# Gates of a hybrid attention layer: the eighth gate pair by Strassen's products too, another order behind attention

### What does this kernel compute?

```python
for l in range(2):
    h = rmsnorm(x, norm_g[l])
    proj = jnp.einsum('bsd,de->bse', h, w_in[l])
    qa, ka, va, za, qb, kb, vb, zb, ga, gb = jnp.split(proj, split_idx, axis=-1)
    ya = chunked_relbias_attention(qa, ka, va, rel_bias[l])
    ya = jnp.einsum('bse,ed->bsd', ya * jax.nn.silu(za), w_a_out[l])
    yb = sliding_window_sink_gqa(rope(qb), rope(kb), vb, sinks[l])
    yb = jnp.einsum('bse,ed->bsd', yb * jax.nn.silu(zb), w_b_out[l])
    merged = jax.nn.sigmoid(ga) * ya + jax.nn.sigmoid(gb) * yb
    x = x + jnp.einsum('bsd,de->bse', merged, w_out[l])
return rmsnorm(x, final_g)
```

### What does the change do?

Pair 0 goes through Strassen's products as well (`PAIRS = range(KC)`), and its ordinary gate products go. Branch A's block 0 stands where they stood, its first half ahead of the last value product. Behind attention come branch A's blocks 1 to 7, then branch B's block 7, then pairs 0 to 7, with branch B's blocks 0 to 6 inside their pairs. The gated A blocks and the first operands of branch A are split some steps sooner, and so the sums of tokens no longer wait for the gates of pair 0. Products 1 and 6 are added in a buffer of their own (`p16`) instead of the gate buffer, and in pairs 6 and 7 the steps of DVE and ACT stand in another order.

```diff
-PAIRS = range(1, KC)
-OPERANDS = [(0, i, "A") for i in range(KC)] + [(0, 0, "B"), (0, 7, "B")]
+PAIRS = range(KC)
+OPERANDS = [(0, i, "A") for i in range(KC)] + [(0, 7, "B")]
...
-GATED_AT = {len(OF_LAYER[0]): (0,), len(OF_LAYER[0]) + 1: (1,), len(OF_LAYER[0]) + 2: (2,), len(OF_LAYER[0]) + 3: (3,)}
+GATED_AT = {55: (0,), 57: (1,), 59: (2,), 61: (3,)}
...
-HALF_AT, HALF_HI_AT = {}, {60: (0,), 61: (1,)}
+HALF_AT, HALF_HI_AT, HALF_LO_AT = {}, {56: (0,), 58: (1,), 60: (2,), 62: (3,)}, {57: (0,), 59: (1,), 61: (2,)}
... TensorE
                     if l == 0 and s == END[0] - 1 + LAG_V:
                         pe.wait_ge(mx_done, END[0])
-                        gate_half(0, 0, 0)
+                        branch_part(0, "A", a_psum(0), 0)
...
-                gate_half(0, 0, 1)
+                branch_part(0, "A", a_psum(0), 1)
+                pe.wait_ge(pl_done, GROUP0[END[0]])
                 pe.wait_ge(pj_out, max(v for n, v in OUT_NO.items() if PIECES[n].l == 0))
-                gate_half(0, 1, 0)
-                gate_half(0, 1, 1)
-                pe.wait_ge(pl_done, GROUP0[END[0]])
-                pe.wait_ge(y_done, END[0])
-                for i in range(KC):
-                    if i == 1:
-                        pe.wait_ge(tanh_done, 1)
+                for i in range(1, KC):
                     wait(pe, evac_done, i - 1)
                     branch_half(i, "A", a_psum(i))
-                branch_half(0, "B", BB)
                 pe.wait_ge(evac_done, KC - 1)
-                branch_half(7, "B", BA)
+                branch_half(7, "B", a_psum(0))
+                pe.wait_ge(y_done, END[0])
... ScalarE (ACT)
-            gate_0(0)
-            operand_hi(2, "A")
-            operand_hi(3, "A")
-            gate_0(1)
             for i in range(KC):
                 if i < 4:
                     operand_hi(4 + i, "A")
                 evac(i, "A", branch_a[:, i, :], a_psum(i))
-                if i == 2:
+                if i == 1:
                     t_part(t1[0][:, :, :], t1[2][:, :, :], 3)
+                elif i == 2:
+                    t_part(t2[0][:, :, :], t2[2][:, :, :], 5)
                 elif i == 3:
-                    t_part(t2[0][:, :, :], t2[2][:, :, :], 5)
-                    operand_hi(0, "B")
+                    operand_hi(7, "B")
                 elif i == 4:
                     t_part(quarter(hTb[0], 0, 1), quarter(h_f[1], 0, 1), 7)
-                    operand_hi(7, "B")
+                    operand_hi(0, "X11")
                 elif i == 5:
                     for j in range(2):
                         t_part(t4[j][0][:, :, :], t4[j][2][:, :, :], 10 + j)
-                    operand_hi(1, "X11")
+                    operand_hi(0, "S2")
+                    operand_hi(0, "X12")
                 elif i == 6:
-                    operand_hi(1, "S2")
-                    operand_hi(1, "X12")
-            operand_hi(1, "S3")
-            operand_hi(1, "S1")
-            operand_hi(1, "B")
-            operand_hi(1, "X22")
-            evac(7, "B", branch_b7[:, :], BA)
+                    operand_hi(0, "S3")
+            operand_hi(0, "S1")
+            operand_hi(0, "B")
+            evac(7, "B", branch_b7[:, :], a_psum(0))
+            operand_hi(0, "X22")
... VectorE (DVE)
-                dve.wait_ge(g_done, 2)
+                dve.wait_ge(pj_done, PN[0, "Z", 7, 1] + 1)
...
                 t_low(t1[1][:, :, :], t1f, t1[0][:, :, :], 1)
                 t_low(t2[1][:, :, :], t2f, t2[0][:, :, :], 2)
+                operand_low(0, "X11")
+                s2(0)
                 t_low(quarter(hTb[1], 0, 1), y12, quarter(hTb[0], 0, 1), 3)
...
             def u2(i):
                 dve.wait_ge(op_done, OP[i, "S2"] + 1)
-                dve.wait_ge(p1_done, i)
-                dve.wait_ge(mg_h, 2 * i)
-                dve.wait_ge(mg_l, 2 * i)
-                dve.tensor_tensor(gate_quarter(0, 1), pair_bank(i, "B"), p1[:, :], ALU.add).then_inc(cut_done, 1)
+                dve.wait_ge(p1_done, i + 1)
+                dve.tensor_tensor(p16[:, :], pair_bank(i, "B"), p1[:, :], ALU.add).then_inc(cut_done, 1)
...
             for i in PAIRS:
-                if i > 1:
+                if i > 0:
                     c12(i - 1)
-                gated_b(i - 1, 1)
-                merged_lo(i - 1, 0)
-                gated_a(i - 1, 1)
+                    gated_b(i - 1, 1)
+                    merged_lo(i - 1, 0)
+                if i == 7:
+                    u2(i)
+                if i > 0:
+                    gated_a(i - 1, 1)
+                if i < 6:
+                    operand_low(i + 1, "X11")
+                if i > 0:
+                    both(i - 1, 1)
+                if i < 6:
+                    s2(i + 1)
+                if i == 7:
+                    u3(i)
+                if i > 0:
+                    merged_lo(i - 1, 1)
                 if i < 7:
+                    u2(i)
+                if i == 6:
                     operand_low(i + 1, "X11")
-                both(i - 1, 1)
-                if i < 7:
                     s2(i + 1)
-                merged_lo(i - 1, 1)
-                u2(i)
```

More of the change, by code:

```diff
@@ L94 @@
            ("kA", 3), ("qA", 3), ("kB", 0), ("vB", 0)] + [("qB", i) for i in range(4)] + [("zA", i) for i in range(4)] +
-          [("zB", i) for i in range(4)] + [("gA", 0), ("gB", 0)] + [("ab", i) for i in range(KC)] +
-          [(k, i) for i in range(1, KC) for k in ("gA", "gB")] + [("out", i) for i in (3, 0, 1, 2, 4, 5, 6, 7)],
+          [("zB", i) for i in range(4)] + [("ab", i) for i in range(KC)] +
+          [(k, i) for i in range(KC) for k in ("gA", "gB")] + [("out", i) for i in (3, 0, 1, 2, 4, 5, 6, 7)],
           [("vA", i) for i in range(4)] + [("qA", i) for i in range(4)] + [("kA", i) for i in range(4)] +
@@ L143 @@
 OP = {(i, x): r for r, (_, i, x) in enumerate(OPERANDS)}
-IN_RING = OP[7, "X11"]
+AHEAD, IN_RING = OP[0, "X11"], OP[7, "X11"]
 HI_TURN = ("X11", "S2", "X12", "S3", "S1", "B", "X22", "S4")
-HI_ORDER = OPERANDS[:10] + [(1, i, x) for i in PAIRS for x in HI_TURN if (i, x) in OP and (i, x) != (7, "B")]
+HI_ORDER = OPERANDS[:AHEAD] + [(1, i, x) for i in PAIRS for x in HI_TURN if (i, x) in OP and (i, x) != (7, "B")]
 HI_NO = {(i, x): c + 1 for c, (_, i, x) in enumerate(HI_ORDER)}
-LO_POOL = OPERANDS[:10] + [(1, i, x) for i in PAIRS for x in ("B", "S4") if (i, x) != (7, "B")]
+LO_POOL = OPERANDS[:AHEAD] + [(1, i, x) for i in PAIRS for x in ("B", "S4") if (i, x) != (7, "B")]
 LO_POOL_NO = {(i, x): c + 1 for c, (_, i, x) in enumerate(LO_POOL)}
@@ L151 @@
 LO_DVE_NO = {a: c + 1 for c, a in enumerate(LO_DVE)}
-CUT_NO = {(i, x): 5 * (i - 1) + c + 1 for i in PAIRS for c, x in enumerate(("u2", "u3", "c22", "c21", "c12"))}
-TANH_NO = {(i, x): 4 * i - 2 + c + 1 for i in PAIRS for c, x in enumerate(("c11", "c22", "c21", "c12"))}
+CUT_NO = {(i, x): 5 * i + c + 1 for i in PAIRS for c, x in enumerate(("u2", "u3", "c22", "c21", "c12"))}
+TANH_NO = {(i, x): 4 * i + c + 1 for i in PAIRS for c, x in enumerate(("c11", "c22", "c21", "c12"))}
 Piece = namedtuple("Piece", "n l kind a b blocks tiles")
@@ L300 @@
 SPLIT_AT = [{}, {}]
-for n, s in ((6, 3), (8, 6), (9, 9), (7, 13), (10, 15), (11, 18), (12, 26), (13, 26), (14, 29), (15, 31), (16, 35), (17, 36),
-             (18, 41), (19, 42), (20, 46), (21, 47), (22, 49), (23, 50), (24, 52), (25, 53), (26, 58), (27, 60)):
+for n, s in ((6, 3), (8, 6), (9, 9), (7, 13), (10, 15), (11, 18), (12, 25), (13, 25), (14, 29), (15, 31), (16, 35), (17, 36),
+             (18, 41), (19, 42), (20, 46), (21, 47), (22, 49), (23, 50), (24, 52), (25, 53)):
     SPLIT_AT[0].setdefault(s, []).append(n)
@@ L307 @@
     for n in some:
-        LOW_AT[0].setdefault(s + (n in IN_A and n != W[0, "kB", 0]), []).append(n)
+        LOW_AT[0].setdefault(s + (n in IN_A), []).append(n)
 LATE1 = W[1, "ab", 0]
@@ L406, in build @@
         v_late = [at(f"v_late{i}", [P, 2, 4, HD], F32R, (96, 98, 100, 156)[i]) for i in range(NA + 1)]
-        qb_st = [[at(f"qb0{i}", [P, 2, NB // CHUNK, 2, CHUNK], F32R, (136, 160)[i]) for i in range(2)],
+        qb_st = [[at(f"qb0{i}", [P, 2, NB // CHUNK, 2, CHUNK], F32R, (136, 166)[i]) for i in range(2)],
                  [at(f"qb1{i}", [P, 2, 2, 2, CHUNK], F32R, 60 + 2 * i) for i in range(2)]]
@@ L419, in build @@
         yb = at("yb", [P, HP, NB], F32, 88)
-        z_act = [at(f"z_act{i}", [P, NB], F32, 170 + 2.5 * i) for i in range(2)]
+        z_act = [at(f"z_act{i}", [P, NB], F32, (153.5, 193)[i]) for i in range(2)]
         yg = [[at("yg_hi", [P, KC, NB], F32R, 136), at("yg_lo", [P, KC, NB], F32R, 156)],
@@ L509, in lo_engine @@
         def lo_engine(n):
-            return "dve" if n == 0 or n == W[0, "vB", 0] or (n >= BEFORE1 and n % 2) else "pool"
+            return "dve" if n == 0 or n in (W[0, "kB", 0], W[0, "vB", 0]) or (n >= BEFORE1 and n % 2) else "pool"
         SPLIT_ORDER = [*range(EARLY), *(n for s in sorted(SPLIT_AT[0]) for n in SPLIT_AT[0][s]),
@@ L562, in used, with entry @@
```

(132 more changed lines are left out.)

59 lines of the change are left out of this document (30 added, 29 removed).

### What did one profiled run look like?

The page is one execution under the profiler, slowest core; times in us unless marked ns, Lnnn a source line. Parts: engine busy times, 40 slices in busy tenths (PEclk is TensorE's granted clock), DMA queues, the critical chain, the costliest instruction groups (busy, mean ns, idle before and its releaser), DMA issues.

```text
span 731.5 us, 12614 instructions; the slowest of 8 cores (729.0 to 731.5 us)
## 1 busy us (share of the span) xinstructions
PE 713.3 (98%) x4710; PEld 679.0 (93%) x4710; DVE 456.4 (62%) x1011; ACT 330.6 (45%) x772; POOL 343.2 (47%) x330
## 2 busy tenths in 40 slices
PE   8999999999999999999999999989999999999996
PEld 5999999999999999999999999988888899988885
DVE  3864776666778887766998878664145325563422
ACT  5533675665655554546364454352312224443201
POOL 3506875665777367844544443333776125331000
PEclk9999999999999999999999999999999999999999
DMA  8433315311212231111212222425324035596860
GB/s 245 135 99 129 117 48 131 108 30 22 102 15 88 69 116 59 58 59 59 87 50 95 73 74 75 147 95 172 123 108 152 1 125 188 168 328 231 270 220 29
DMA packets 27230, 82.32 MB, mean 113 GB/s; under 512 B 4097, under 2 KB 4993, under 8 KB 27170
## 3 DMA queue, kind: packets, MB, share of 16 engines
q1 hardware_dynamic: 27170, 81.52, 34.5%
HBM read 79.76 MB, written 5.82 MB: 117 GB/s over the span
## 4 chain that ended last, share of the span: by engine, by line
PE 84%; DVE 7%; ACT 3%; issue 2%; DMA 2%; SPq 1%; POOLq 0%; POOL 0%; DVEq 0%; ACTq 0%
PE acc L1077 20%; PE acc L1079 20%; PE acc L1078 20%; PE acc L1127 8%; PE acc L1223 3%; PE acc L1210 3%; DMA xt<-x 2%; PE acc L1452 2%; PE acc L1185 2%; PE acc L1186 2%; PE acc L1441 1%; PE acc L1198 1%; DVE pt L1960 1%; PE acc L1230 1%; PE acc L1213 1%
## 5 line engine op out<-in xcount | busy, mean ns | idle before, releaser
L1077 PE MATMUL acc<-hTb,w_hi 128*128 128x320 f32 x352 | 109.6, 311 | 0.0
L1079 PE MATMUL acc<-hTb,w_lo 128*128 128x320 f32 x352 | 108.8, 309 | 0.0
L1078 PE MATMUL acc<-hTb,w_hi 128*128 128x320 f32 x352 | 108.8, 309 | 0.0
L920 POOL TENSOR_TENSOR w_lo<-w_raw,w_hi 128x1024 fp32r<-128x1024 f32 x38 | 95.9, 2525 | 25.1 <-ACT w_hi L1478 23.0
L953 POOL TENSOR_TENSOR bm<-bias,pad_f 128x640 f32<-128x640 f32 (+1 forms) x48 | 75.2, 1568 | 0.9
L982 POOL TENSOR_SCALAR s<-s,small 128x640 f32<-128x640 f32 (+1 forms) x48 | 37.6, 784 | 77.0 <-DVE small L1948 76.8
L1567 ACT ACTIVATE s<-s,small 128x640 f32<-128x640 f32 (+1 forms) x48 | 39.0, 812 | 61.2 <-DVE small L1932 61.0
L1077 PE MATMUL acc<-w_hi,hTb 128*128 128x256 f32 (+1 forms) x216 | 66.6, 308 | 0.0
L1078 PEld LDWEIGHTS acc<-hTb,w_hi 128*128 128x128 f32 x352 | 66.2, 188 | 0.0
L1077 PEld LDWEIGHTS acc<-hTb,w_hi 128*128 128x128 f32 x352 | 66.2, 188 | 0.0
L1079 PEld LDWEIGHTS acc<-hTb,w_lo 128*128 128x128 f32 x352 | 66.1, 188 | 0.0
(11 more groups left out here) (291 smaller groups left out, 2036.9 us busy)
## 6 DMA issues: line engine op xcount, KB each, us to landing
w_raw<-weights SPq DMA_DIRECT2D x72, 512.0 KB, 5.0
pair_raw<-weights SPq DMA_DIRECT2D x14, 512.0 KB, 5.4
wy_raw<-weights SPq DMA_DIRECT2D x12, 512.0 KB, 7.2
bias<-bias_dram SPq DMA_DIRECT2D x16, 320.0 KB, 4.1
xt<-x SPq DMA_DIRECT2D x8, 512.0 KB, 12.0
ring_raw<-weights SPq DMA_DIRECT2D x16, 256.0 KB, 3.7
wo_raw<-weights SPq DMA_DIRECT2D x6, 512.0 KB, 7.5
bias_dram<-ext_dram SPq DMA_DIRECT2D x1, 2560.0 KB
```

Of the source, the lines that this page charges most:

```text
L920: pool.tensor_tensor(lo, raw, hi.bitcast(F32), ALU.subtract).then_inc(lo_pool, 1)
L1077: pe.matmul(dst, stat[0], mov[0], start=first, stop=False, skip_group_check=read_between)
L1078: pe.matmul(dst, stat[0], mov[1], start=False, stop=False, skip_group_check=read_between)
L1079: return pe.matmul(dst, stat[1], mov[0], start=False, stop=last, skip_group_check=read_between)
```

### What were the times without the change?

| | before |
|---|---|
| median of three runs | 733.55 us |
| the profiled execution's own time | 733.38 us |
| its span on the slowest core (core 4) | 731.5 us |
| PE busy | 713.3 us (98%), 4710 matmuls |
| DVE busy | 456.4 us (62%) |
| ACT busy | 330.6 us (45%) |
| POOL busy | 343.2 us (47%) |
| PE's share of the chain that ended last | 84% |

### What happened to the run time?

New time over old: 1.0107, so slower.

The kernel after takes 740.8 us against 733.25 us of the kernel before, timed beside it: ratio 1.0107, interval 1.0094 to 1.0119, thus 7.5 us slower.

What follows compares the result with a forecast made beforehand. TensorE (PE) was taken to bound the stage. Savings of 6.7 us against 8.5 us of new waits and 1.6 us of lower clock gave about +3 us: 736.5 us, range 730 to 742.

Steps and rivals of the forecast that it cites:

- the gain at the end: Near the end: both PE waits for the sum of products 1 and 6 go, 3.3 us, with 1.6 us of slow matmuls.
- the slow matmuls: Added for the clock: one drop like that behind the first wait near the end of the kernel before, 1.6 us.
- The waits that were foreseen: PE waits in the branch blocks: about 3 us in the first two, 2 in the middle, 3.5 before branch 7B; 8.5 us.
- 14 us for both: Without pair 0's ordinary gates, PE comes about 14 us earlier to branch A and to the first Strassen operands.
- the evacuation behind S2: On ACT, branch A's block 6 evacuated behind S2 of pair 0, near 374 us; PE waits 3.5 us before branch 7B.
- the other waits of the branches: PE waits about 3 us in the first two branch blocks and 2 us in the middle.
- the twelve matmuls: Gate pair 0 falls from 96 matmuls to 84, at 0.15 us each: 1.8 us saved.
- The way in which it would not have been slower: DVE's sums run mostly at 1.49 us, waits shrink to 4 us, none drops the clock: about 731 us.

### Why was the prediction right in its direction and too small?

The forecast was 736.5 us, about 3 us slower, range 730 to 742; measured 740.8 us, 7.5 us slower. The time lies in the range and within 2%, and the direction is right; the size is off by a factor of more than two. Three terms failed: the last attention units were given no wait and cost 2.4 us, the gain at the end was put at 4.9 us and was 3.3 us, and the slow matmuls were put at 1.6 us and were 2.9 us. The waits that were foreseen came 1 us shorter on the slowest core.

**The main cause.** The ordinary products of gate pair 0 were work that PE could do while DVE made the token sums for Strassen's products. Without them PE would come some 14 us earlier to branch A's blocks (96 matmuls of 0.147 us) and, as branch B's block 0 moved behind the first Strassen products too, 17.6 us earlier to the first of these (120 matmuls); both are estimates without waits. The forecast took 14 us for both. But the sums start no earlier, 351.92 us in the kernel after and 351.73 before, and S2, the sum of weight blocks that DVE makes behind them, is ready at 375.1 us against 380.8. The first Strassen product came only 4.9 us earlier (mean of the cores); nearly all the rest went into waits and slow matmuls. PE's idle time from 300 us to the output products went from 3.3 to 10.4 us. With the evacuations on ACT ahead of what waits for S2 and DVE's low parts of branch A one attention step later, the kernel took 736.4 us; with DVE's sums cut short as well (five of eleven on 8 of 320 columns), 730.0 us. The part of the chain on DVE that this cut took away, 5.1 us, is thus worth 6.4 us, and the two places in the programs together 4.4 us.

**Right: the evacuation behind S2.** The forecast put the evacuation of branch A's block 6 near 374 us and a wait of 3.5 us before branch 7B; it came at 376.2, with a wait of 3.67 us on the slowest core. The time was 1 to 2 us early by the forecast's own terms: sums that end near 370.5 us, low parts of 3 to 4 us and two steps of 0.69 us make 374.9 to 375.9 us for S2's end alone, and S2 ended at 375.1. PE, too, came later than foreseen, near 373.3 us instead of 372 (367 plus 5 us of waits), so that the close agreement of the wait is partly luck; on five of the eight cores it was 2.1 us. With nothing but this evacuation put ahead of S2 the kernel took 737.9 us, 2.9 us less.

**Right, near enough: the other waits of the branches.** Expected 5 us for the first two blocks and the middle; measured 1.3 us for branch A's first block, 0.3 us right behind its first half, before the last value product, and 2.2 us before block 4 on the slowest core. With the wait before branch 7B that is 7.5 us, against 8.5 us foreseen.

**Missed: the last attention units.** The forecast had no term for waits ahead of branch A, although the split of its inputs moves to earlier attention steps. There DVE waits 1.07 us for ACT's hi part and adds the values late, and PE waits 0.86 and 1.58 us for that. With nothing but DVE's low parts one step later these two waits were gone and the kernel took 737.5 us, 3.3 us less. PE came 3.2 us sooner to the last value product, and as DVE's token sums also started 3.2 us sooner, what came behind hardly changed: waits and slow matmuls up to the first Strassen product were 8.4 us, and 8.3 us with this edit.

**Mis-sized: the end.** Both waits for the sum of products 1 and 6, 3.3 us, were to go, with 1.6 us of slow matmuls. Measured: idle time from 3.3 to 0.8 us, slow matmuls from 1.0 to 0.2 us in the mean of the cores, 3.3 us together instead of 4.9. The 1.6 us were read on one core; only four of eight had them. What is left is mostly 0.6 us at ACT's copy of product 1 in pair 7, whose cause stays open. The own buffer and the new order of pairs 6 and 7 alone, on the kernel before, gave 732.4 us, 1.1 us less; there the copy made no wait, but the output weights came 2.1 us late. The kernel after also splits those sooner.

**Mis-sized: the clock.** One drop of 1.6 us was added. On the slowest core there were two, with granted clocks of 0.50 between 344 and 346 us and between 379 and 381 us, and in the mean of the cores 2.9 us of slow matmuls. But slow matmuls ahead of a later wait only shorten that wait: from the last value product to the first Strassen product cores 0 and 3 took the same time within 0.1 us, one with 7.1 us of waits and 1.9 us of slow matmuls, the other with 4.3 and 4.8 us. Only a drop behind the last wait, 1.6 us on five cores, is added to the time. So the waits and the slow matmuls are surer as a sum, 12.5 us, than each by itself.

**Right: the twelve matmuls.** 4710 became 4698, 1.8 us.

The forecast's terms were -1.8, -4.9, +8.5 and +1.6, together +3.4 us. As measured: -1.8 for the matmuls, -3.3 for the end, +9.6 for waits ahead of Strassen's products (4.1 up to the last value product and 5.5 behind it, of which 2.4 were not foreseen), +2.9 for the clock: +7.4 us.

The way in which it would not have been slower, sums that mostly run at 1.49 us and leave only 4 us of waits, came in part: the first five sums took 1.48 to 1.50 us each. But the eleven sums ended at 370.9 us, no sooner than the 370.5 us foreseen (349.5 us plus 21 us). They had started 2.4 us later than foreseen, and branch B's low parts before them were stretched, 5.23 us for four against 4.12 us before. These are DVE's rows of before (core 4) and GpSimd's of the kernel after (core 2):

```profile
346.41 4.12 DVE L1984 SCALAR_TENSOR_TENSOR yg_lo<-yb,yg_hi 128x640 fp32r<-128x640 f32 x4
```

```profile
358.35 2.32 POOL L997 TENSOR_TENSOR ring_lo<-ring_raw,ring_hi 128x512 fp32r<-128x512 f32 x1 [7.04 <-ACT ring_hi L1600]
```

The sum at 359.54 us took 2.48 us, and GpSimd's instruction beside it ran from 358.35 to 360.67: the 1.13 us of overlap are about the 0.99 us by which the sum was longer. The Trainium skill says of this, in "SBUF — State Buffer", section "SBUF: two separate sides", that VectorE with two SBUF inputs and a GpSimd instruction that reads SBUF take one pair of ports by turns, for a whole instruction each; the trace agrees, with these numbers.

### What carries over to other kernels?

Work that is dearer than its replacement can still be the cover under which another engine prepares the next stage: before it is removed, read when the operands of what moves forward are ready, not only when PE could use them. On an engine that works in program order, put what frees a bank ahead of what waits for a long chain, and look again after each mend, for the wait may only move. The first evacuation moved won 2.9 us and the later low parts 3.3 us; together, and with one more evacuation and two hi parts moved, they won 4.4 us, because DVE's chain stood behind both: cut by 5.1 us, it gave 6.4 us more.

### What did the runs show that was not expected?

- The same wait was followed by a lower clock on some cores only. Before, all eight cores waited 1.8 us at about 476 us; on four of them 13 matmuls soon behind it started 0.25 to 0.27 us apart (core 4, granted clock 0.53 from 477 to 479 us), on the other four only the first distance was as long (core 0, granted clock 1.00).
- The longer wait need not be the one that a lower clock follows: in the kernel after, core 2, matmuls were slow behind the waits of 1.3 us (341.40) and 3.67 us (376.93), and not behind the one of 2.18 us (358.92).
- Cutting 5.1 us out of DVE's chain gave 6.4 us of time: with the waits, 0.8 us of slow matmuls went too.
